# The front end of a four-stage diffusion backbone: raw inputs transposed first, three-product complex tables, one scan over all groups, adaLN work beside the gate

## The chip, the core and the metric

The kernel runs on one core of a Trainium2 chip. The metric is the device time of one execution in microseconds; lower is better. The shapes are fixed: 256 latent tokens, 256 context tokens, width 1024, float32.

## What is computed

Two trunk layers. Layer 0 mixes tokens by an S5 state-space mixer (64 groups of 16 channels, 64 complex states each, both directions) with a gated linear unit, then a dense SwiGLU (d_ff 2816). Layer 1 mixes by centred pooling, then runs a top-2-of-8 expert SwiGLU (d_ff 3584). Every sub-layer has a norm, a shift and a scale and a gate from a conditioning vector, and a residual. Only the latent stream is returned, so from the context only the S5 state at its end is needed.

```
for each direction (1 = reversed):
    lam_bar = exp(lam * step);  b_bar = ((lam_bar - 1) / lam) * b
    h_ctx  = recurrence(b_bar u_ctx)          # h[n] = lam_bar h[n-1] + (b_bar u)[n]
    h_lat  = recurrence(b_bar u_lat), started from the last context state
    y_lat += Re(c h_lat)
z = gelu(y_lat + d u_lat);  out = z * sigmoid(z @ glu_w + glu_b)
u = rms_norm(h) * gain * (1 + scale) + shift;   shift, scale, gate = silu(c) @ ada_w + ada_b
```

## The kernel before

Tokens lie in 32 chunks of 8. Inside a chunk the mixer is a 128x128 Toeplitz block per group, across chunks a recurrence in lam_bar to the 8th over 32 context and 32 latent chunks. The order of work is written out by hand: each engine has its own program (`block.sync`, `gpsimd`, `scalar`, `tensor`, `vector`), and semaphores tie them together. SP issues the large loads; ScalarE's queue issues the DRAM round trips.

- *Discretisation* (VectorE, L1112 to L1191): exp by a power series and 6 squarings, powers 0 to 8 of lam_bar, b_bar, and a version of it times lam_bar.
- *P and G tables.* `p_table` (L1193) is B times powers, 8 groups a batch, 8 batches, six instructions of 128x1024 each (complex product in four real ones and two sums); `g_table` is C times powers in the same six. GpSimd makes G tables 0 to 5 and P tables 4 and 5, VectorE the others. TensorE turns P (`p_transpose`, L786), ScalarE takes it out as E (`p_evac`, L471).
- *adaLN* (`ada`, L771): 48 units of 1 MB of `ada_w` (two layers, three parts, eight k), each four matmuls of 512 columns side by side, through a ring of three slots. `mod_add` adds the bias, `mod_out` writes the row to DRAM, from where it is read back broadcast.
- *Modulated input.* The tokens are modulated row-wise after part 0 (L1232 to L1238), transposed (L796), written to DRAM by ScalarE's queue (L484) and read back by channel (`U_in`, 16 transfers, L490).
- *States.* `e_matmul` (L810) gives the input of the recurrence, `e_evac` (L503, L506) stores it, `scan` (L1278, L1281, L1284) runs 62 steps for one half of the groups, then, at the end of the program's front, 62 for the other.
- *Kernels.* `kernels` (L833) makes the filter taps of 8 groups, `kernels_to_dram` (L512) and `toeplitz_in` (L522) turn them through DRAM into Toeplitz blocks, `inside` (L843) applies these, `from_states` (L855) adds what comes from the chunk states.
- *End of the mixer.* GELU, z through DRAM (L545, L602), transposes (L912), 32 gate matmuls (L924), sigmoid, residual, norm (L1355, L1356), transposes, and then the dense layer, whose first matmul is L940. Its weights are split into two parts, w_hi by ScalarE (L591) and w_lo by VectorE (L1365).

Of the kernel before, what the change touches and what calls it, by code (L numbers as in the profile page):

```python
# [18 lines left out]

# [25 lines left out]
NADA = 3  # L45
# [5 lines left out]
def build(nc, x_in, ctx_in, cond_in, ada_w, ada_b, norm_mix, norm_ffn, norm_final,  # L51
          lam_re, lam_im, log_step, b_re, b_im, c_re, c_im, d_skip, glu_w, glu_b,
          pool_w, pool_b, pool_scale, w_gate, w_up, w_down, router, e_gate, e_up, e_down,
          consts, pool_mat, out):
# [4 lines left out]
    mod_d = nc.dram_tensor("mod_scratch", (2, 2, NMOD * D), F32).ap()  # L59
# [6 lines left out]
    with ctx:  # L66
# [8 lines left out]
        def at(o, *dims, of=None):  # L75
# [3 lines left out]
            v = (of or mem)[:, o:o + n]  # L79
# [15 lines left out]
        era = [s5_mem]  # L95
# [9 lines left out]
        G_re = take(HG, CH, GW)  # L105
        G_nim = take(HG, CH, GW)
        E_off = o[0]
        E_sb = take(2, BG, 2, P)
        b_raw = at(E_off, 2, GROUPS, GW, of=s5_mem)
        e_off = o[0]  # L110
        e_sb = take(2 * NCH, 2, HG)
        bc = at(e_off, 4, D, of=s5_mem)
        U_off = o[0]
        U_sb = take(GROUPS, 2 * NCH)
        tmp = at(U_off, 32, GROUPS, of=s5_mem)
        M_off = o[0]
        M_sb = take(2, BG, P)
        S_rhs = take(2, HG, NCH)
        ut = at(M_off, 2, TT, D, of=s5_mem)
        P_re = take(BG, CH, GW)  # L120
        P_im = take(BG, CH, GW)
        C_sb = take(2, GROUPS, GW)
        Bp_sb = take(2, GROUPS, GW)
        Bb_sb = take(2, GROUPS + 1, GW)
        pw = take(4, GROUPS, CH)
        T_sb = take(4, 2, 240)
        T_mid = take(4, 2, GW)
        DU_off = o[0]

        y_in = take(BG, CH, GW)  # L130
        y_sb = take(CH, BG * GW)
        stage = at(DU_off, 4, 512, of=s5_mem)
        N_off = o[0]
        tmpP = take(BG, CH, GW)
        tmpG = take(BG, CH, GW)
        Npow = at(N_off, CH + 1, 2, GROUPS, of=s5_mem)
        LT = take(2, 2, GROUPS)
        sc4 = take(2, 2, HG)
        sc2 = take(2, HG)
        D_sb = take(GROUPS // 4)  # L140
        DD = take(GROUPS // 4, GW)
        adab = take(2, 512)
        mod_sb = take(512)
        cs = take(2, KT, 2)
        assert o[0] <= TOTAL - NADA * 2048, o[0]
        ring_a = at(TOTAL - NADA * 2048, NADA, 2048, of=s5_mem)

# [45 lines left out]
        ADA_UNITS = 2 * 3 * KT  # L193

# [38 lines left out]
        def _(sp):  # L233
            sp.dma_start(at(0, 4, P), consts).then_inc(S("consts_in"), 16)
            sp.dma_start(cs[:, 0], cond_in).then_inc(S("cond_in"), 16)
            for j, src in enumerate((lam_re, lam_im, log_step)):
                sp.dma_start(tmp[:, j], src).then_inc(S("lam_in"), 16)
# [68 lines left out]
        def _(pool):  # L306
# [23 lines left out]
            for b in range(4):  # L330
                g_table(b)
# [1259 lines left out]
```

## Time and profile before

| | |
|---|---|
| median of 3 runs (lowest to highest) | 1745.69 us (1739.82 to 1749.05) |
| the profiled execution | 1746.83 us |
| its span in the profile | 1745.3 us |
| TensorE, VectorE, ScalarE, GpSimd busy | 80%, 73%, 51%, 8% |
| mean granted TensorE clock | 0.883 of 2.4 GHz |

Times in the trace count from the start of the span. "Busy" is the time in which an engine executes something; the value in square brackets behind a timeline row is the idle time ahead of it and what ended that. A number of matmuls in a row counts records: a float32 matmul leaves two, a transpose one. An arrow names output and input; `s_mem` is the large SBUF area of the mixer, `common_mem` a smaller one, `late_mem` that of the later stages.

### The profile page before, as it was taken

The page shows a single profiled execution, that of the slowest core. Times are in us where ns is not written, and L with a number is a line of the kernel's source. Part 1 is how long each engine was busy: PE and PEld are TensorE (multiplying, and loading weights), DVE is VectorE, ACT ScalarE, POOL GpSimd, SP SyncE. Part 2 cuts the span into 40 slices and gives each one's busy share as a digit, 9 for nine tenths or more (in the row PEclk, how much of TensorE's full clock was granted, in tenths as well). Part 3 has the DMA queues.
Part 4 walks back from the last instruction along what each step waited for, and adds up shares of the span by engine and source line. Part 5 has one row for each costly group of instructions (what it writes and reads, how often), then busy time and mean ns, then how long its engine had stood idle before and what let it go on. Part 6 is the DMA issues. An engine that isn't in the chain of part 4 may idle for free.

```text
span 1745.3 us, 19100 instructions
## 1 busy us (share of the span) xinstructions
PE 1392.6 (80%) x7554; PEld 1122.9 (64%) x7554; DVE 1274.4 (73%) x1608; ACT 885.0 (51%) x704; POOL 140.3 (8%) x86
## 2 busy tenths in 40 slices
PE   3026656536499995569999999999999999999991
PEld 0014234413299994458888888888888888888881
DVE  8983657691545443639888888988988888888884
ACT  1012314211243331336777777776777767777771
POOL 2910227100000000010000000000000000000001
PEclk9557767666799997679999999999999999999996
DMA  9019874377865451239999999999999999999982
GB/s 351 19 61 168 293 181 182 120 174 250 352 261 196 170 213 74 108 147 385 380 381 385 366 401 379 361 407 373 376 391 370 394 374 366 407 374 365 382 316 86
DMA packets 96496, 494.70 MB, mean 283 GB/s; under 512 B 18864, under 2 KB 31152, under 8 KB 42896
## 3 DMA queue, kind: packets, MB, share of 16 engines
q1 hardware_dynamic: 65312, 448.18, 66.3%
q10 hardware_dynamic: 25568, 24.25, 6.6%
q0 software_dynamic: 5520, 20.97, 3.1%
q8 instruction: 62, 1.02, 0.2%
q14 instruction: 34, 0.28, 0.0%
HBM read 473.42 MB, written 19.96 MB: 283 GB/s over the span
## 4 chain that ended last, share of the span: by engine, by line
PE 74%; DVE 13%; DMA 6%; ACT 3%; ACTq 3%; issue 1%; POOL 0%; DVEq 0%; POOLq 0%; SPq 0%
PE bank L1031 12%; PE bank L1035 12%; PE bank L1032 12%; PE bank L1058 6%; PE bank L1059 6%; PE bank L1063 6%; PE bank L940 3%; PE bank L941 2%; PE bank L945 2%; DMA s_mem<-kernel_scratch 2%; PE bank L924 2%; PE bank L1043 1%; ACTq L490 1%; PE bank L843 1%; PE bank L967 1%; PE bank L968 1%
## 5 line engine op out<-in xcount | busy, mean ns | idle before, releaser
L1365 DVE TENSOR_TENSOR w_lo<-weight_ring,w_hi 128x2048 fp32r<-128x2048 f32 x369 | 824.1, 2286 | 76.7 <-ACT w_hi L591 76.1
L591 ACT ACTIVATE w_hi<-weight_ring 128x2048 fp32r<-128x2048 f32 x369 | 685.6, 1915 | 56.8 <-PE bank L1063 54.3
L1031 PE MATMUL bank<-w_hi,x_hi 128*128 128x512 f32 x896 | 355.9, 397 | 1.4 <-DVE x_lo L1484 1.4
L1032 PE MATMUL bank<-w_hi,x_lo 128*128 128x512 f32 x896 | 350.2, 391 | 0.0
L1035 PE MATMUL bank<-w_lo,x_hi 128*128 128x512 f32 x896 | 240.7, 391 | 1.2 <-DVE w_lo L1365 1.2
L1035 PEld LDWEIGHTS bank<-w_lo,x_hi 128*128 128x128 f32 x896 | 168.7, 188 | 36.9 <-DVE w_lo L1365 1.7
L1031 PEld LDWEIGHTS bank<-w_hi,x_hi 128*128 128x128 f32 x896 | 169.1, 189 | 36.0 <-DVE x_lo L1484 1.8
L1032 PEld LDWEIGHTS bank<-w_hi,x_lo 128*128 128x128 f32 x896 | 169.2, 189 | 33.4
L1058 PE MATMUL bank<-w_hi,h_hi 128*128 128x512 f32 x448 | 175.2, 391 | 1.4 <-DVE h_lo L1479 1.4
L1059 PE MATMUL bank<-w_hi,h_lo 128*128 128x512 f32 x448 | 174.4, 389 | 0.0
L701 ACT ACTIVATE late_mem<-bank 128x512 f32<-128x512 f32 x56 | 33.5, 598 | 189.5 <-PE bank L1035 189.5
L1063 PE MATMUL bank<-w_lo,h_hi 128*128 128x512 f32 x448 | 119.8, 389 | 0.0
L771 PE MATMUL bank<-s_mem 128*2 128x512 f32 x384 | 65.9, 805 | 57.9 <-DMA s_mem<-ada_w 57.1
L786 PE MATMUL bank<-common_mem,s_mem 128*128 128x128 f32 x128 | 26.5, 378 | 104.6 <-DVE s_mem L1205 86.7
L1058 PEld LDWEIGHTS bank<-w_hi,h_hi 128*128 128x128 f32 x448 | 84.1, 188 | 18.9 <-DVE h_lo L1479 1.6
L1063 PEld LDWEIGHTS bank<-w_lo,h_hi 128*128 128x128 f32 x448 | 84.1, 188 | 17.6
L1059 PEld LDWEIGHTS bank<-w_hi,h_lo 128*128 128x128 f32 x448 | 84.1, 188 | 17.2
L786 PEld LDWEIGHTS bank<-common_mem,s_mem 128*128 128x128 f32 x128 | 21.0, 195 | 112.1 <-DVE s_mem L1205 90.7
L940 PE MATMUL bank<-x_hi,w_hi 128*128 128x256 f32 x352 | 87.9, 289 | 1.4 <-DVE x_lo L1375 1.4
L941 PE MATMUL bank<-x_lo,w_hi 128*128 128x256 f32 x352 | 87.7, 288 | 0.0
L381 POOL DMA_DIRECT2D expert_rows<-late_mem x8 | 4.3, 538 | 948.6 <-ACT late_mem L716 948.6
L1479 DVE TENSOR_TENSOR h_lo<-bank,h_hi 128x512 fp32r<-128x512 f32 x56 | 38.7, 691 | 55.9 <-ACT h_hi L709 55.9
(249 smaller groups left out, 1524.0 us busy)
## 6 DMA issues: line engine op xcount, KB each, us to landing
weight_ring<-e_gate SPq DMA_DIRECT2D x112, 1024.0 KB, 7.3
weight_ring<-e_up SPq DMA_DIRECT2D x112, 1024.0 KB, 8.0
weight_ring<-e_down SPq DMA_DIRECT2D x112, 1024.0 KB, 7.1
s_mem<-ada_w SPq DMA_DIRECT2D x48, 1024.0 KB, 7.4
weight_ring<-w_gate SPq DMA_DIRECT2D x11, 1024.0 KB, 4.9
weight_ring<-w_up SPq DMA_DIRECT2D x11, 1024.0 KB, 5.8
weight_ring<-w_down SPq DMA_DIRECT2D x11, 1024.0 KB, 4.9
expert_rows<-late_mem POOLq DMA_DIRECT2D x1, 8192.0 KB, 24.3
```

The costliest lines, as they stand in the source:

```text
L591: nc.scalar.activation(w_hi[:, u % NPIECE], ring[:, u % NSLOT], ACT.Copy).then_inc(S("high"), 1)
L771: ins = mm(bank[n % 2][32 * q:32 * q + 2, :], cs[:, 1, k], ring_a[:, u % NADA, q * 512:(q + 1) * 512], start=k == 0, stop=k == KT - 1, til ...
L786: ins = tr(psum(2 + n % 2, 4, P)[:, i], t[:, g].rearrange("p k h -> p (k h)"), ident)
L940: mm(dst[f], wh[:, k, F[f]], x_hi[:, k], start=f == 0 and k == 0, stop=False)
L941: mm(dst[f], wh[:, k, F[f]], x_lo[:, k], start=False, stop=False)
L1031: mm(dst, x_hi[:, 4 * half + k, 0:P], wh[:, k], start=half == 0 and k == 0, stop=False)
L1032: mm(dst, x_lo[:, 4 * half + k, 0:P], wh[:, k], start=False, stop=False)
L1035: ins = mm(dst, x_hi[:, 4 * half + k, 0:P], wl[:, k], start=False, stop=half == 1 and k == 3)
L1058: mm(bank[4 + h][:, :], h_hi[:, 2 * half + f], wh[:, f, cols], start=c == 0 and half == 0 and f == 0, stop=False)
L1059: mm(bank[4 + h][:, :], h_lo[:, 2 * half + f], wh[:, f, cols], start=False, stop=False)
L1063: ins = mm(bank[4 + h][:, :], h_hi[:, 2 * half + f], wl[:, f, h * 512:h * 512 + 512], start=False, stop=c == NF1 - 1 and half == 1 and f == 1)
L1365: tt(w_lo[:, u % NPIECE], ring[:, u % NSLOT], w_hi[:, u % NPIECE].bitcast(F32), SUB).then_inc(S("low"), 1)
```

## The change

- Loads: step sizes and the raw x and ctx come first; C after the input matmuls; x is loaded again for the residual (its place holds C and Toeplitz blocks in the meantime).
- Input: ScalarE builds 4 diagonal matrices of the inverse norms; TensorE multiplies raw x and ctx by them, which transposes and normalises in one (`x_transpose`, 32 matmuls). Modulation then is one ScalarE instruction per 128 channels and stream, with per-partition scale and bias (`modulate`).
- Tables: a complex product from three real ones. E tables: K1 = (B_re − B_im) W_re, then two products and two sums; all 8 on VectorE. G tables keep the three products apart (3 instructions of 128x1024), and TensorE adds them in PSUM: 48 matmuls per batch in `kernels` instead of 32, 256 in all in `from_states` instead of 128.
- Scan: one, for all 64 groups, after all eight e_matmul batches. The context's last state comes from a tree of pairwise combinations; the latent part takes 31 steps of three instructions.
- `inside` and `from_states` accumulate in the same banks, GELU reads these; `y_out` and `inside_out` go.
- adaLN: the bias is added by TensorE; ring of four slots for the first 8 units, then two. 17 of 48 units come after y, 13 of them between the gate matmuls. Biases, modulation rows and the kernels are moved by GpSimd's queue, the U loads by SP's.

```diff
-NADA = 3
+NADA = 4
+NRING = 2
@@ sync
+            ada_load(0, KT)
+            sp.wait_ge(S("xn_pe"), KT)
+            for j, src in enumerate((c_re, c_im)):
+                sp.dma_start(C_sb[:, j], src).then_inc(S("c_in"), 16)
...
+            ada_load(KT, 31)
...
+            sp.wait_ge(S("m_done"), 8)
+            sp.dma_start(glu_sb[:, 0:KT - 1], glu_v[:, 0:KT - 1]).then_inc(S("glu_in"), 16)
+            sp.wait_ge(S("mod_out"), 128)
+            sp.dma_start(glu_sb[:, KT - 1:KT], glu_v[:, KT - 1:KT]).then_inc(S("glu_in"), 16)
+            sp.dma_start(hlat, x_in.rearrange("(t p) n -> p t n", p=P)).then_inc(S("x_again"), 16)
+            ada_load(31, ADA_UNITS)
@@ gpsimd
-            for b in range(4):
-                g_table(b)
...
+            def kernels_to_dram(h):
+
+                pool.wait_ge(S("T_ready"), 4 * (h + 1))
+                for q in range(4):
+                    pool.dma_start(t_d[h * HG + q:(h + 1) * HG:4].rearrange("m h n -> h m n"),
+                                   T_sb[32 * q:32 * q + GW].rearrange("p b j n -> p (b j) n")).then_inc(S("t_out"), 16)
...
+            kernels_to_dram(0)
+            mod_out(1)
+            bias_in(2)
@@ scalar
+                for k in range(KT):
+                    for s in range(2):
+                        v = xnT[:, k].rearrange("p (b s a) -> p b s a", b=CH, s=2)[:, :, s]
+                        nc.scalar.activation(v, v, ACT.Identity, bias=mod_shift[:, k, 1 - s:2 - s],
+                                             scale=mod_scale[:, k, 1 - s:2 - s]).then_inc(S("u_mod"), 1)
...
+            xn_evac()
+            act.wait_ge(S("pow_ready"), 1)
+            powers_out(pwE, Npow[:, 1:CH + 1, 0], "W_out")
...
+            mod_evac(0)
+            modulate()
+            for b in range(6):
+                E_evac(b)
             e_evac(0)
...
+            mod_evac(1)
+            kernels_evac(4)
+            kernels_evac(5)
             toeplitz_in(0)
+            kernels_evac(6)
+            kernels_evac(7)
+            start_states(1, 0, 1)
+            toeplitz_in(1)
+            mod_evac(2)
             toeplitz_in(2)
+            start_states(2, 1, 16)
+            toeplitz_in(3)
@@ tensor
+                        ins = mm(psum(2 + k % 2, 4, P)[:, i], src[:, i % 2, k * P:(k + 1) * P], diag[:, d], start=True, stop=True)
...
+            for j in range(4):
                 t, c = j // 2, j % 2
...
                 ins.then_inc(S("glu_pe"), 1)
+                ada(35 + 3 * j, 38 + 3 * j)
+            ada(47, ADA_UNITS)
@@ vector
+            for b in range(8):
+                tt(K1, over(B_dif, b), by(pwE, 0, b), MUL)
...
+                link(tt(E_re, over(B_nim, b), by(pwE, 1, b), MUL))
+                tt(E_re, E_re, K1, ADD).then_inc(S("E_re"), 1)
...
+                link(tt(E_im, over(B_re, b), by(pwE, 2, b), MUL))
+                tt(E_im, E_im, K1, SUB).then_inc(S("E_im"), 1)
...
+            for a in range(1, NCH):
+                i = NCH - 1 + a
+                prev = h0 if a == 1 else e_sb[:, i - 1]
+                link(tt(sc, prev.unsqueeze(2).to_broadcast([P, 2, 2, GROUPS]), LT, MUL))
+                link(tt(sc[:, 0], sc[:, 0], e_sb[:, i], ADD))
+                ins = tt(e_sb[:, i], sc[:, 0], sc[:, 1], ADD)
+                link(ins)
+                if a in (15, 27, 31):
+                    dve.sem_inc(S("states"), 1)
```

TensorE around the end of the mixer, before: the last Toeplitz part, the states, z transposes, gate matmuls, and the transposes ahead of the dense layer.

```order
L843 MATMUL bank<-s_mem 32x128 x16
L771 MATMUL bank<-s_mem 2x512 x20
L843 MATMUL bank<-s_mem 32x128 x16
L855 MATMUL bank<-s_mem 32x128 x64
L912 MATMUL bank<-common_mem,late_mem 128x128 x16
L924 MATMUL bank<-glu_sb,late_mem 128x512 x32
L912 MATMUL bank<-common_mem,late_mem 128x128 x16
```

The same place in the changed program (L836 is an adaLN unit, 4 matmuls; L846 the bias of a part; L922 is `inside`, L933 `from_states`, L978 the z transposes, L989 the gate matmuls).

```order
L922 MATMUL bank<-s_mem 32x128 x8
L836 MATMUL bank<-s_mem,common_mem 2x512 x8
L933 MATMUL bank<-s_mem 32x128 x256
L836 MATMUL bank<-s_mem,common_mem 2x512 x4
L846 MATMUL bank<-s_mem,common_mem 2x512 x4
L836 MATMUL bank<-s_mem,common_mem 2x512 x12
L978 MATMUL bank<-common_mem,late_mem 128x128 x16
L989 MATMUL bank<-glu_sb,late_mem 128x512 x8
L836 MATMUL bank<-s_mem,common_mem 2x512 x12
L989 MATMUL bank<-glu_sb,late_mem 128x512 x8
L836 MATMUL bank<-s_mem,common_mem 2x512 x8
L846 MATMUL bank<-s_mem,common_mem 2x512 x4
```

Both halves of the states now stand at one place, and adaLN units stand behind y and between the four groups of gate matmuls. (What follows these rows goes on in the same way.)

TensorE earlier, where the kernels and the Toeplitz part stand in the changed program (L890 is e_matmul, L907 `kernels`; a row of 96 is two batches of 48).

```order
L890 MATMUL bank<-s_mem 128x64 x32
L836 MATMUL bank<-s_mem,common_mem 2x512 x4
L907 MATMUL bank<-s_mem 32x128 x96
L836 MATMUL bank<-s_mem,common_mem 2x512 x8
L907 MATMUL bank<-s_mem 32x128 x96
L836 MATMUL bank<-s_mem,common_mem 2x512 x8
```

All kernels now stand behind all eight e_matmul batches (L890); before, four of them stood ahead of these.

## Rows read from the trace of the kernel before

**Rows 1.** Windows by stage: stretch, its length, then busy (count) per engine, clock, DMA share, GB/s

```profile
52.00:92.00 40.00, 0.00 (x0) 0.00 (x0) 39.42 (x15) 0.20 (x1) 39.14 (x14) 0.50 0.00 0
...
479.00:1745.00 1266.00, 1174.16 (x5762) 994.14 (x5760) 958.74 (x603) 782.49 (x562) 16.33 (x24) 0.96 0.81 317
```

**Rows 2.** Timeline, end of the mixer

```profile
418.07 3.77 PE L912 MATMUL bank<-common_mem,late_mem 128*128 128x128 f32 x16 [11.53 <-DMA late_mem<-z_scratch]
...
422.53 29.61 PE L924 MATMUL bank<-glu_sb,late_mem 128*128 128x512 f32 x64 [0.69 <-ACT late_mem L611]
...
453.44 3.69 ACT L591 ACTIVATE w_hi<-weight_ring 128x2048 fp32r<-128x2048 f32 x2
...
469.86 1.97 PE L912 MATMUL bank<-common_mem,late_mem 128*128 128x128 f32 x8 [17.72 <-DVEq L1357]
...
478.43 0.58 PE L940 MATMUL bank<-x_hi,w_hi 128*128 128x256 f32 x1 [1.41 <-DVE x_lo L1375]
```

**Rows 3.** Timeline, 43 to 97 us: start, duration, engine, line, operation, out<-in

```profile
43.44 1.90 DVE L1174 TENSOR_TENSOR s_mem<-s_mem 128x64 f32<-128x64 f32 x1
...
47.14 0.21 DVE L1176 TENSOR_TENSOR s_mem<-s_mem 128x64 f32<-128x64 f32 x1
...
84.82 2.83 DVE L1191 TENSOR_TENSOR s_mem<-s_mem 128x1024 f32<-128x1024 f32 x1
86.65 2.78 POOL L323 TENSOR_TENSOR s_mem<-s_mem 128x1024 f32<-128x1024 f32 x1
...
94.09 1.22 DVE L1202 TENSOR_TENSOR s_mem<-s_mem 128x1024 f32<-128x1024 f32 x1
```

**Rows 4.** Chain of waits: start, duration, what

```profile
194.58 9.65 DMA kernel_scratch<-s_mem
...
210.83 18.28 DMA s_mem<-kernel_scratch
...
348.55 2.03 PE bank L833 x64
...
366.52 8.57 DMA s_mem<-kernel_scratch
...
383.77 13.46 DMA s_mem<-kernel_scratch
...
403.04 3.51 PE bank L855 x119
```

**Rows 5.** Groups by form up to 478 us: count, busy us, mean ns

```profile
L1278 DVE TENSOR_TENSOR s_mem<-s_mem 128x64 f32<-128x64 f32 x248 | 44.1, 219 | 21.7 <-ACT s_mem L506 21.7
...
L843 PE MATMUL bank<-s_mem 128*32 128x128 f32 x128 | 21.9, 389 | 34.0 <-DMA s_mem<-kernel_scratch 34.0
...
L471 ACT ACTIVATE s_mem<-bank 128x512 f32<-128x512 f32 x32 | 18.3, 596 | 114.1 <-issue 61.2 <-PE bank L786 52.8
```

**Rows 6.** Timeline from the start

```profile
5.84 0.23 DVE L1115 SCALAR_TENSOR_TENSOR s_mem<-s_mem 128x64 f32<-128x64 f32 x1
...
19.08 1.89 PE L771 MATMUL bank<-s_mem 128*2 128x512 f32 x8 [19.08 <-DMA s_mem<-ada_w]
...
21.52 1.89 PE L771 MATMUL bank<-s_mem 128*2 128x512 f32 x8 [0.55 <-DMA s_mem<-ada_w]
...
27.28 0.23 DVE L1153 COPY s_mem<-s_mem 128x128 f32<-128x128 f32 x1
```

**Rows 7.** Timeline, 142 to 200 us

```profile
142.02 1.15 PE L833 MATMUL bank<-s_mem 64*32 64x128 f32 x64 [1.37 <-DVE s_mem L1259]
...
188.85 1.06 ACT L503 ACTIVATE s_mem<-bank 64x512 f32<-64x512 f32 x1
...
196.79 0.35 DVE L1278 TENSOR_TENSOR s_mem<-s_mem 128x64 f32<-128x64 f32 x2
...
197.51 0.35 DVE L1278 TENSOR_TENSOR s_mem<-s_mem 128x64 f32<-128x64 f32 x2
```

**Rows 8.** Where `ada_w` loads (L250) landed; they are 48

```profile
DMA to landing us min/median/max: 4.7/7.4/16.2
```

More of the change, by code:

```diff
@@ new lines, in ada_load @@
+            def ada_load(first, last):
+                for u in range(first, last):
+                    l, r, k = u // (3 * KT), u // KT % 3, u % KT
+                    slot, loads = ada_slot(u)
+                    if u >= NADA:
+                        sp.wait_ge(S("ada_used"), u - (NADA if u < KT else NRING) + 1)
+                    sp.dma_start(ring_a[slot], ada_w[l, k * P:(k + 1) * P, r * 2048:(r + 1) * 2048]).then_inc(ada_full[slot], 16)
+            ada_load(0, KT)
+            sp.wait_ge(S("xn_pe"), KT)
@@ L358, in _ @@
+            for b in range(4, 8):
+                kernels_sum(b)
+            kernels_to_dram(1)
+            mod_out(2)
+            for n in range(3, 6):
+                bias_in(n)
+                mod_out(n)
             zeros = xT[:, 0:4].rearrange("p k n -> p (k n)")
@@ L508, in kernels_to_dram @@
[L508 to L520 removed]
+                        copy(dst[64:P, :, :, s * NCH:(s + 1) * NCH], back, "e_out")
@@ L897, in _ @@
-            ada(40, 43)
-            inside(4)
-            inside(5)
-            ada(43, 48)
-            inside(6)
-            inside(7)
+            pe.wait_ge(S("ident_in"), 16)
+            ada(0, 4)
+            x_transpose()
+            ada(4, 8)
+            mod_transpose()
+            for b in range(6):
+                E_transpose(b)
+            e_matmul(0)
+            E_transpose(6)
+            e_matmul(1)
+            E_transpose(7)
+            for b in range(2, 8):
+                e_matmul(b)
+                if b % 2:
+                    ada(8 + b // 2 - 1, 8 + b // 2)
@@ L903, in _ @@
+            u = 11
+            for b in range(0, 8, 2):
+                kernels(b)
+                kernels(b + 1)
+                ada(u, u + 2)
+                u += 2
+            ada(u, u + 3)
+            u += 3
+            for b in range(8):
+                inside(b)
+                if b < 7:
+                    ada(u, u + 1)
+                    u += 1
+            ada(u, 31)
+            from_states(0)
             from_states(1)
-            def transpose_rows(src, done, read, base):
+            ada(31, 35)
@@ L908, in transpose_rows @@
+            def transpose_rows(src, done, read, base, first=0):
                 for j in range(4):
@@ new lines, in _ @@
+            tt(V_tab, V_tab, V_part, ADD).then_inc(S("V_ready"), 1)
+            dve.wait_ge(S("V_ready"), 1)
+            for (rows, re), (_, im) in zip(halves(V_tab[:, :, 0]), halves(V_tab[:, :, 1])):
+                by_k = [pwG[rows, j].rearrange("p g k -> p k g") for j in range(3)]
+                tt(by_k[1], im, re, SUB)
+                link(stt(by_k[2], re, -1.0, im, MUL, SUB))
+            dve.wait_ge(S("c_in"), 32)
+            link(tt(C_sum, C_sb[:, 0], C_sb[:, 1], ADD))
+            dve.wait_ge(S("V_out"), 2)
```

880 lines of the change are left out of this document (394 added, 486 removed).

## Prediction

> **What bounds the kernel now.** I read the page first, then the windows by stage, which split the span in two [rows 1]: from 479 us on TensorE is busy for 1174 of 1266 us at a mean clock of 0.96, while the 479 us before hold all of the change and little TensorE work (no matmul at all from 52 to 92 us). So what counts is when the dense layer's first matmul starts; before, at 478.43 us [rows 2]. What follows is the same code, and I take its 1745.3 − 478.4 = 1266.9 us over unchanged.
>
> The chain of waits then shows what the front end consists of. First VectorE, together with GpSimd: with both at work a tensor_tensor of 128x1024 takes 2.83 us, with GpSimd idle 1.22, and one of 128x64 takes 1.90 instead of 0.21 [rows 3]. Then round trips through DRAM: 9.65 us to write the filter kernels, 18.28, 8.57 and 13.46 us to read them back as Toeplitz blocks [rows 4]. Then two recurrences of 62 steps of three pairs, 248 instructions of each of three kinds [rows 5]; work of both halves interleaved with them; and the end, z through DRAM, 29.6 us of gate matmuls, norm, first matmul [rows 2].
>
> **The change, part by part**, as a timeline of the new program; times are us from the start.
>
> *Power series.* The step sizes load first (VectorE starts at 4.3; before 5.8 [rows 6]). Before, 50 linked instructions of 64 to 256 columns made the series and the squarings, and it had its powers at 27.3 [rows 6], 21.4 us after it began. Now each round has an instruction or two less (5 rounds of the series instead of 6); by the spacing of such rows 16.7 us: powers at 21.
>
> *Raw input.* The input no longer waits for the modulation, but its matmuls stand behind four adaLN units on TensorE. A unit (1 MB) came every 2.45 us [rows 6]; with 3.2 MB ahead of it instead of 4.4 the fourth has landed at 23 and is used at 25. The 32 matmuls with the scaled diagonal follow, in 8 groups: ScalarE's copy of 128x512, 0.60 us [rows 5], with both handshakes makes about 1.05 per group, the first two slower at the low clock: 36. ScalarE is in order, so its two copies of the powers come behind: 38. VectorE had them ready at 21 and waits 12 us in between: the first loss.
>
> *E tables.* Five instructions a table for six, of 1.22 us [rows 3], since GpSimd has no tables any more: 6.1 us, eight of them 49. ScalarE does the modulation (adaLN sum at 40.5; 16 instructions of 128x256 at 0.35, as a 128x512 takes 0.60 [rows 5]) until 50 before it takes out the first table: 5 us of stall in VectorE, and 2 more where two groups' e_matmul stand between tables 5 and 7. End of E: 95.
>
> *G tables.* 10 us of small instructions and V, then 24 products without a link, 3.5 us a table: 106 to 134. Beside them ScalarE empties e banks, per batch two times 1.06 for one direction [rows 7] and as much again for the other, 4.27 us; six batches end at 131. Hidden both ways.
>
> *Scan.* Twelve whole-width instructions of 1.22, twelve shorter, and four squarings of the step matrix: 25 us. Then 31 steps of 256, 128 and 128 columns, linked: 0.46 + 0.32 + 0.32 = 1.10 us, 34 us in all. VectorE ends at 193; before, 2 x 62 steps at 0.72 us [rows 7], 90 us. But after its first result, at 159, nobody waits for it: TensorE and the DMAs are later.
>
> *Kernels and Toeplitz.* 48 matmuls a batch instead of 32. 32 took 1.15 us at the high clock and 2.03 at the low one [rows 4, 7]; TensorE comes to them from a busy stretch with little idle between, so 1.73. From 131: batches 0 to 3 and four units to 143; GpSimd's sums for them, held up beside the scan, to 146; the write as before, 11 us, 157. Batches 4 and 5 wait in ScalarE for it, so batches 6 and 7 run from 158 to 164. The first Toeplitz read is issued at 159, but the first `inside` starts at 179, behind five units on a ring of two slots. `inside` is 3.1 us a batch at the low clock (8 matmuls, 0.39 each [rows 5]), a unit 1.9 [rows 6]. Four Toeplitz reads as before; two buffers hide the second, but the third is issued at 192 (ScalarE waits for the sum of part 2) and the fourth behind ScalarE's 7 us of starting states, at 203. Issues of 3.5 us with the 8.57 or 13.46 us behind them [rows 4] make 12 to 17 us, so they land at 206 and 218: `inside` ends at 227, two more units 231.
>
> *From the states.* 256 matmuls in place of 128; four run beside each other, a quad at 0.39 us as in `inside`, or at 3.51 / 16 = 0.22 us at the high clock [rows 4]: 64 quads, a quarter of them slow: 16 us, 247.
>
> *The end.* TensorE sat idle for 11.53 us between the states and the z transposes [rows 2], 1.3 of it VectorE's additions of y, which vanish: 10 us. Unit 31's bias row is loaded only after y is done, and units 33 and 34 follow: TensorE is free at 261. Transposes 4.4. Gate matmuls: 9.0 + 3 x 6.85. Between them stand three units each time: two lie in the ring, the third was issued when the first was used and lands after at least 4.7 us [rows 8]: 6.9 us a block, of which three lie ahead of the last gate matmul. **This is where the change pays back: 21 us**, TensorE 316 instead of 295. And SP loads the dense weights only behind unit 47 and pool_w: by 2.5 us a MB the first lands at 330, the second at 333. ScalarE splits both (1.9 us each [rows 2]) before it squares the residual, so the norm waits 9 us more than it did: u1 at 344, first matmul 8.6 us later [rows 2]: **353**. The last units and their bias rows lie below this.
>
> Sum: 353 against 478.4, 125 us less. The profiled execution took 1746.83 us, so 1621.8; the median of three is 1745.7, 1.1 below it, and my handshakes are rounded down more often than up. I say **1622**.
>
> **Where rule and row part.** The change moves the kernel writes and the modulation rows to GpSimd's queue, beside the scan. In the rows a GpSimd instruction and VectorE's of the same time stretch to the same 2.8 us [rows 3]: each waits for the other. If an issue waits like that for one 128x1024 instruction of 1.22 us, the eight issues of the two kernel writes cost up to 10 us, in my range. The Trainium skill ("SBUF — State Buffer", § A bandwidth-pool intuition that's wrong and § Who interferes with whom) says instead that tensor_tensor leaves descriptor writing alone and that copies and tensor_scalar from SBUF to SBUF block it. By it the tree's eight short copies and scalings would cost under 2 us and the sum would stay at 1622. No run here shows it yet.
>
> **Rivals.**
> *Colder and later (0.17).* TensorE ran batches 4 to 7 of `kernels` at the low clock, though two thirds busy (2.03 us every 2.9 [rows 4]). If the new batches do too, they cost 8 x 1.22 = 10 us more, the 256 matmuls up to 9; units landing in the median 7.4 us [rows 8] instead of 4.8 add 2.6 in each of three blocks, 8; two reads at the longest 18.3 [rows 4] another 8. Together 35: 1657. For it: the gaps on the Toeplitz reads. Against: the batches now follow each other.
> *Faster (0.16).* The reads land in the shortest time I find (12 us), the clock is high in `inside` and for the 256 matmuls: −7, −12, −5: 1598.
> *The tables do not get faster (0.03).* If 2.83 us belonged to the broadcasting shape and not to GpSimd, 40 + 24 instructions cost 1.6 more each: +103, 1725. Against it stands the row of 1.22 at the same line form with GpSimd idle [rows 3].
> *Slower than before (0.04): the ring of two.* 37 units go through two slots after 131, two per round trip. If a landing is long, units set the pace of TensorE's stream, and `inside`, the states and the gate matmuls queue behind them. Each us of landing beyond 5 costs up to half a us a unit, 18 us in all. At 11.9 us in the mean the 125 us are used up; at 14 the time is 1622 + 9 x 18 = 1784. The longest single landing was 16.2, the median 7.4, but those stood in a queue of three [rows 8]; for it speaks that glu_w, z rows and adaLN rows now share the DMAs with them.
>
> **How the numbers follow.** Forecast as worked out, within some 20 us: 0.60. The cases on the fast side reach to 1596; on the slow side the range takes in the cold case: 1596 to 1662. Outside lie the two last rivals and the tails, 0.15 or so. A change of 0.5%, 9 us, is about what a measurement here can tell from none. Faster: 0.60 + 0.17 + 0.16 and the tables' case at 1725 (over 9 us faster, 0.02 of its 0.03) less 0.01 for the unforeseen: 0.94; within: 0.02; slower: 0.04.
>
> **What would show it.** First matmul of the dense layer at 335 to 370 us; 128x1024 instructions at 1.2 us throughout and no GpSimd table; VectorE idle for 10 to 15 us ahead of the E tables; scan over before the last `inside`; `inside` waiting for DMA in its third and fourth pair; blocks of near 7 us between the four groups of gate matmuls; weight splits waiting for their DMA; after that point 1267 us. I am wrong if the stretch behind the first dense matmul moves by over 5 us, if the scan ends last, or if TensorE waits longer for adaLN units than for Toeplitz blocks before the gate.

## Result and profile after

The changed kernel took 1663.15 us in the median of 4 runs (1660.49 to 1668.63); the kernel before, 1743.36 us (4 runs). The ratio is 0.9541, 95% interval 0.9503 to 0.9579: faster by 80 us, where I had said 124 us faster with a range that ended 1.2 us below the measured time. The direction was right, a third of the gain was missing.

Windows of the changed kernel, answering to [rows 1] (stretch, length, busy time and count of TensorE, its weight loads, VectorE, ScalarE, GpSimd, then granted clock, DMA share, GB/s):

```profile
104.00:151.00 47.00, 47.00 (x219) 41.76 (x218) 29.41 (x27) 27.59 (x39) 2.25 (x4) 0.50 0.14 46
182.00:208.00 26.00, 9.39 (x47) 0.71 (x41) 23.50 (x71) 2.31 (x10) 3.30 (x8) 0.50 1.08 248
208.00:258.00 50.00, 26.28 (x212) 17.40 (x211) 5.60 (x17) 17.90 (x14) 1.97 (x4) 0.77 0.94 241
281.00:308.00 27.00, 11.38 (x56) 3.58 (x48) 0.00 (x0) 4.03 (x7) 6.06 (x12) 0.68 0.87 314
308.00:363.00 55.00, 43.62 (x144) 14.94 (x144) 3.30 (x4) 3.66 (x5) 4.00 (x8) 0.88 0.50 181
```

The first row has no gap on TensorE at all, at the lower of its two clocks (0.50, 1.2 GHz), while the DMAs stand almost idle. In the second and third the DMAs are full and TensorE is half idle. In the last, the gate matmuls, neither is full.

The timeline of the changed kernel at the same places as [rows 2, 3, 6], line numbers of the new kernel: L1256 to L1261 are the E tables, L890 `e_matmul`, L836 an adaLN unit, L907 `kernels`, L922 `inside`, L989 the gate matmuls, L1008 the first dense matmul.

```profile
20.28 0.69 DVE L1224 TENSOR_TENSOR s_mem<-s_mem 128x512 f32<-128x512 f32 x1
36.99 1.22 DVE L1251 TENSOR_TENSOR s_mem<-s_mem 128x1024 f32<-128x1024 f32 x1 [10.57 <-ACT s_mem L465]
52.71 1.23 DVE L1260 TENSOR_TENSOR s_mem<-s_mem 128x1024 f32<-128x1024 f32 x1 [6.05 <-PE bank L878]
94.29 1.23 DVE L1261 TENSOR_TENSOR s_mem<-s_mem 128x1024 f32<-128x1024 f32 x1
...
135.58 13.92 PE L890 MATMUL bank<-s_mem 128*128 128x64 f32 x64
149.42 1.88 PE L836 MATMUL bank<-s_mem,common_mem 128*2 128x512 f32 x8
151.24 3.63 PE L907 MATMUL bank<-s_mem 64*32 64x128 f32 x165
...
208.03 3.41 PE L922 MATMUL bank<-common_mem,s_mem 128*32 128x128 f32 x15
238.63 3.41 PE L922 MATMUL bank<-common_mem,s_mem 128*32 128x128 f32 x15 [13.78 <-DMA common_mem<-kernel_scratch]
...
288.43 1.88 PE L846 MATMUL bank<-s_mem,common_mem 2*2 2x512 f32 x8 [6.68 <-DMA s_mem<-ada_b]
301.93 1.89 PE L836 MATMUL bank<-s_mem,common_mem 128*2 128x512 f32 x8 [8.28 <-DMA s_mem<-ada_w]
303.75 3.58 PE L978 MATMUL bank<-common_mem,late_mem 128*128 128x128 f32 x16
...
315.08 1.90 PE L836 MATMUL bank<-s_mem,common_mem 128*2 128x512 f32 x16
321.01 1.89 PE L836 MATMUL bank<-s_mem,common_mem 128*2 128x512 f32 x8 [4.04 <-DMA s_mem<-ada_w]
354.13 9.14 PE L989 MATMUL bank<-glu_sb,late_mem 128*128 128x512 f32 x16
...
400.32 0.58 PE L1008 MATMUL bank<-x_hi,w_hi 128*128 128x256 f32 x1 [1.41 <-DVE x_lo L1395]
```

And the adaLN loads (L281), answering to [rows 8]: who waited for them, and how long from issue to landing.

```profile
PE bank L836: 74.6, 21
DMA to landing us min/median/max: 4.7/7.6/18.6
```

My timeline against this one, in us from the start:

| | said | measured | error | grown by |
|---|---|---|---|---|
| powers ready | 21 | 21.0 | 0 | |
| E tables end | 95 | 95.5 | +1 | |
| `kernels` may start on TensorE | 131 | 151.2 | +20 | **+20** |
| first Toeplitz read issued | 159 | 174.8 | +16 | −4 |
| first `inside` | 179 | 208.0 | +29 | **+13** |
| last `inside` ends | 227 | 250.9 | +24 | −5 |
| y done | 247 | 280.9 | +34 | **+10** |
| TensorE free for z | 261 | 303.8 | +43 | **+9** |
| last gate matmul ends | 316 | 363.3 | +47 | +4 |
| first dense matmul | 353 | 400.3 | +47 | 0 |
| from there to the end | 1266.9 | 1266.8 | 0 | |

The profiled execution took 1668.63 us, 5.5 above the median. Two things went wrong: 20 us in one stretch before 151 us, and 27 us in pieces behind it, at nearly each of which TensorE waits for a DMA. How long a unit took from issue to landing differed by stage; here for the loads issued from 182 to 208 us, from 258 to 303 us, and from 308 to 363 us:

```profile
s_mem<-ada_w SPq DMA_DIRECT2D x4, 1024.0 KB, 10.1
s_mem<-ada_w SPq DMA_DIRECT2D x4, 1024.0 KB, 11.0
s_mem<-ada_w SPq DMA_DIRECT2D x9, 1024.0 KB, 4.9
```

In the last stretch the median is what the prediction took; in the two before it is over twice that. (Of the units behind y, nine lie between the four gate groups and the last four follow the last group.)

The first theory (A) is that TensorE's own time for the state contributions at the low clock was the missed term. The rival (B) is that the landings of the adaLN units, two in flight, decide the rest and would have absorbed the first loss.

### The profile page after: what moved, and what is told of

It is laid out like the page before. It is cut to its first block, busy times and chain, and to the rows that moved or that the text cites. A ratio compares the mean times of both kernels' runs of the same rounds, so it can differ in the third digit from the quotient of the medians.

```text
span 1667.1 us, 19636 instructions
## 1 busy us (share of the span) xinstructions
PE 1427.5 (86%) x8150; PEld 1155.1 (69%) x8150; DVE 1149.7 (69%) x935; ACT 910.5 (55%) x770; POOL 57.6 (3%) x98
## 4 chain that ended last, share of the span: by engine, by line
PE 81%; DMA 8%; DVE 6%; ACT 2%; issue 1%; SPq 1%; POOL 0%; ACTq 0%; DVEq 0%; POOLq 0%
PE bank L1100 12%; PE bank L1104 12%; PE bank L1101 12%; PE bank L1127 6%; PE bank L1128 6%; PE bank L1132 6%; DMA s_mem<-ada_w 6%; PE bank L890 3%; PE bank L1008 3%; PE bank L1009 3%; PE bank L1013 3%; PE bank L836 2%; PE bank L989 2%; PE bank L1112 1%; PE bank L1035 1%; PE bank L1036 1%
## 5 line engine op out<-in xcount | busy, mean ns | idle before, releaser
L465 ACT ACTIVATE s_mem<-bank 128x512 f32<-128x512 f32 (+5 forms) x119 | 66.3, 603 | 149.7 <-PE bank L846 69.1
L836 PE MATMUL bank<-s_mem,common_mem 128*2 128x512 f32 x384 | 67.0, 779 | 74.6 <-DMA s_mem<-ada_w 74.6
L1008 PE MATMUL bank<-x_hi,w_hi 128*128 128x256 f32 x352 | 87.8, 288 | 1.4 <-DVE x_lo L1395 1.4
L836 PEld LDWEIGHTS bank<-s_mem,common_mem 128*2 128x2 f32 x384 | 7.3, 84 | 110.9 <-DMA s_mem<-ada_w 76.5
L1008 PEld LDWEIGHTS bank<-x_hi,w_hi 128*128 128x128 f32 x352 | 69.4, 197 | 2.2 <-DVE x_lo L1395 1.8
```

The source lines that it names most:

```text
L465: nc.scalar.activation(dst, src, ACT.Copy).then_inc(S(name), n)
L836: ins = mm(bank[n % 2][32 * q:32 * q + 2, :], cs[:, 1, k], ring_a[slot][:, q * 512:(q + 1) * 512], start=k == 0, stop=False, tile_position ...
L1008: mm(dst[f], wh[:, k, F[f]], x_hi[:, k], start=f == 0 and k == 0, stop=False)
```

## Experiments

**half_e: half of the state contributions.**

```
-                    for i in range(8):
+                    for i in range(0, 8, 1 if b < 2 else 2):
```

> Leaves out every second matmul of the state contributions in groups 2 to 7 (96 of 256 instructions), so what TensorE does there is 3.5 us a group instead of 6.9; the output is not the reference's. Theory A (TensorE at the low clock was the missed term: 6.9 us a group against the 4.27 us of ScalarE that I had booked): the first kernels matmul starts at 132 to 136 us instead of 151.2, and the first dense matmul 15 to 20 us earlier than 400.3. Theory B (the adaLN units with their ring of two set TensorE's pace behind that place anyway): kernels start as early, but the first dense matmul moves by less than 8 us, the units' waits grow by the rest. Theory C (VectorE's G tables or ScalarE's copies held that stretch): kernels start within 4 us of 151.

1646.71 us (1646.15 to 1648.16), ratio 0.9444 (0.9420 to 0.9468): 16.4 us under the changed kernel. The last group ended at 132.5 us, 17 us sooner, and the first dense matmul came at 379.3, 21 us sooner (the profiled execution of the changed kernel stands 5.5 us above its median, so the medians' 16.4 is the better number). Timeline of this run:

```profile
124.22 3.68 PE L890 MATMUL bank<-s_mem 128*128 128x64 f32 x16
128.48 4.03 PE L890 MATMUL bank<-s_mem 128*128 128x64 f32 x16 [0.58 <-ACT s_mem L465]
132.44 1.88 PE L836 MATMUL bank<-s_mem,common_mem 128*2 128x512 f32 x8
134.25 2.01 PE L907 MATMUL bank<-s_mem 64*32 64x128 f32 x80
```

Now TensorE waits for ScalarE's copies (L465) between the groups, as I had drawn it. Theory A holds for the first 20 us, and what is won there reaches the end undiminished: C falls, and B's claim that the units would absorb a gain of this size falls too.

**small_units: the units' loads cut to an eighth.**

```
+                    n = 2048 if u < KT else 256
-  ring_a[slot], ada_w[l, k * P:(k + 1) * P, r * 2048:(r + 1) * 2048]
+  ring_a[slot][:, 0:n], ada_w[l, k * P:(k + 1) * P, r * 2048:r * 2048 + n]
```

> Loads only 256 of the 2048 columns of adaLN units 8 to 47 (128 KB instead of 1 MB each); the rest of a slot keeps old data, so the modulation is wrong; TensorE's work is the same. Theory B (landings of units are on the path behind 151 us): the chain of the changed kernel shows some 85 us of waits for units from 151 to 372 us; with landings of 2 to 3 us instead of 5 to 10, and the Toeplitz reads alone on the DMAs, the first dense matmul comes at 335 to 350 us instead of 400. Theory A (only the low clock before 151 was missed, the units stand beside other waits): 385 to 400 us.

1613.03 us (1594.58 to 1617.60), ratio 0.9252 (0.9228 to 0.9275): 50 us less, so B is right about the size of the units' bill. The run takes seven eighths of these bytes off the DMAs, so it does not tell the wait for the ring from the crowding of the Toeplitz reads and z beside it (ring4_gates does, for the stretch behind y). In the profiled run the first dense matmul came at 325.8 us, sooner than expected; the four longer runs would put it at 344 to 349, an estimate from their times. Five runs gave 1594.58 and four times 1612.68 to 1617.60; the fastest, which is the profiled one, had a mean granted clock of 0.927, the others 0.915 or 0.916. Its windows and timeline show where:

```profile
105.00:133.00 28.00, 25.73 (x213) 23.00 (x215) 27.27 (x25) 26.18 (x36) 2.25 (x4) 0.97 0.04 11
```

```profile
115.20 3.79 PE L891 MATMUL bank<-s_mem 128*128 128x64 f32 x32
119.52 4.09 PE L891 MATMUL bank<-s_mem 128*128 128x64 f32 x32 [0.53 <-ACT s_mem L466]
123.54 1.04 PE L837 MATMUL bank<-s_mem,common_mem 128*2 128x512 f32 x8
128.83 4.07 PE L891 MATMUL bank<-s_mem 128*128 128x64 f32 x32 [0.53 <-ACT s_mem L466]
```

TensorE's instructions up to here are those of the changed kernel, but the clock went to 1.00 at some 106 us and stayed: six groups and the two units between them took 28 us instead of 45, paced by ScalarE, and ended at 132.9. I had said 131. So the prediction's stretch exists; the profiled execution of the changed kernel ran it at the low clock, and by their times most others did too. This is an observation that no experiment was aimed at, and it is the best evidence for A. Two other kernels show such a single run: powers_early 1649.56 at a clock of 0.910 among 1661.94 to 1669.80 at 0.899 or 0.900, weights_first 1639.34 at 0.912 among 1653.30 to 1655.52 at 0.898 to 0.902. half_e, which hardly depends on it, spread over 2 us. The mean clock by itself shows no such thing, though: of the executions of the kernel before, those at 0.910 to 0.915 (1743.31, 1744.67, 1745.70, 1747.60 us) took no less than those at 0.882 to 0.891, and of these few single runs only the one of small_units was profiled.

**kernels_between and heater: can other work raise the clock?** The first moves two batches of `kernels` between the groups, the second adds 96 matmuls of that form ahead of group 2.

```
                 if b % 2:
                     ada(8 + b // 2 - 1, 8 + b // 2)
+                if b == 3:
+                    kernels(0)
+                if b == 5:
+                    kernels(1)
```

> Issues the kernels matmuls of batch 0 behind group 3 of the state contributions and those of batch 1 behind group 5, instead of behind group 7; same work. In the changed kernel TensorE is busy without a gap from 104 to 151 us at a granted clock of 0.50, and the clock is 1.00 some 2.3 us into the kernels matmuls. If it is the kind of work that the clock follows, groups 4 and 5 run in 3.5 to 4.3 us instead of 6.9, groups 6 and 7 perhaps too, and the last group ends 6 to 12 us earlier, the first dense matmul 5 to 12 us. If the kernels matmuls there stay at the low clock or the clock falls back at once, nothing changes in the end (within 3 us).

1664.15 us (1662.93 to 1665.77), ratio 0.9543 (0.9518 to 0.9568): no change. The last group ended at 146.6 us, 3 sooner; the clock was 0.97 from 125 to 130 us, behind batch 0, and 0.50 from 130 to 135. With two batches of `kernels` already done TensorE stood 7 us ahead at 148 us, but it waited 3.49 us for a unit, and the next batches started at 155.4, 2.8 us sooner than in the changed kernel. A gain of this size the units did swallow for the most part, as B said; half_e's 17 us they did not.

```
+            for j in range(2):
+                for f, lhs in enumerate((B_dif, B_nim, B_re)):
+                    for n in range(16):
...
+                        mm(psum(4 + d, 4, P)[32 * q:32 * q + 32, 2 * j + n // 8],
...
             for b in range(2, 8):
                 e_matmul(b)
```

> Adds 96 matmuls of the form of the kernels batches, whose results nobody reads, ahead of group 2 of the state contributions, where the granted clock was 0.50. They cost 3 to 5 us there. If the clock rises during them, as it did 2.3 us into the kernels matmuls, and then stays up, the six groups take 28 us as in the profiled run of small_units instead of 45, and the first dense matmul comes 10 to 14 us earlier. If it falls back within a group, as behind batch 0 in kernels_between, the end is 0 to 4 us later.

1666.62 us (1664.41 to 1672.21), ratio 0.9567 (0.9543 to 0.9591): no gain. Timeline of this run:

```profile
103.90 4.90 PE L955 MATMUL bank<-s_mem 64*32 64x128 f32 x192 [0.69 <-ACT s_mem L465]
108.73 3.79 PE L890 MATMUL bank<-s_mem 128*128 128x64 f32 x32
...
118.04 3.79 PE L890 MATMUL bank<-s_mem 128*128 128x64 f32 x32
122.37 5.19 PE L890 MATMUL bank<-s_mem 128*128 128x64 f32 x32 [0.54 <-ACT s_mem L465]
127.49 1.89 PE L836 MATMUL bank<-s_mem,common_mem 128*2 128x512 f32 x8
129.31 13.92 PE L890 MATMUL bank<-s_mem 128*128 128x64 f32 x64
```

The clock did rise, three and a half groups ran fast, then it fell (1.00 from 124 to 125 us with TensorE 0.89 busy, 0.54 in the next), and the rest ran as before: six groups in 34.5 us instead of 45, less 4.9 us for the heater; 5.6 us were left of it in the trace and nothing in the median. This execution was the fastest of the four; whether the clock rose in the others is not shown. Neither outcome that I wrote down came exactly. The clock rose during the added work, but it did not stay up.

**powers_early: the "first loss".** ScalarE's `powers_out` and the negation of B, each with its wait, move ahead of `xn_evac()`.

> ScalarE copies the powers out and negates B before it empties the banks of the raw input, so VectorE's wait of 10.6 us ahead of the E tables goes. My prediction called this wait the first loss. Theory 1 (it was one): all tables, and the first dense matmul, come 6 to 10 us earlier. Theory 2 (the second table waits for banks that ScalarE empties only behind the modulation, at 50 us, whatever VectorE did before): the third table starts at 55 us as before, VectorE's wait only moves behind the second table, and the first dense matmul stays at 400 within 3 us.

1662.98 us (1649.56 to 1669.80), ratio 0.9524 (0.9467 to 0.9582): within the interval of no change. Timeline of VectorE in this run:

```profile
26.63 1.23 DVE L1251 TENSOR_TENSOR s_mem<-s_mem 128x1024 f32<-128x1024 f32 x1
...
40.77 1.22 DVE L1256 TENSOR_TENSOR s_mem<-s_mem 128x1024 f32<-128x1024 f32 x1 [6.87 <-PE bank L878]
...
52.64 1.23 DVE L1260 TENSOR_TENSOR s_mem<-s_mem 128x1024 f32<-128x1024 f32 x1 [9.39 <-PE bank L878]
```

The tables start 10.4 us sooner and L1260 of the second table at 52.64 instead of 52.71: most of the wait only moved. Theory 2 holds for the start of the third table (55.16 against 55.23). The last table ends 3.1 us sooner (92.4 against 95.5), since the later stall shrank, and the first dense matmul came at 396.1, 4.2 us sooner than in the trace of the changed kernel; as that one stands 5.5 us above its median and this one 1.0 above its own, nothing is left of it, and the medians differ by 0.2.

**weights_first.** The loads of the first two dense weights go ahead of units 44 to 47, their splits ahead of the last sigmoid.

```
-            ada_load(31, ADA_UNITS)
+            ada_load(31, 44)
+            sp.dma_start(ring[:, 0], w_gate[0]).then_inc(full[0], 16)
+            sp.dma_start(ring[:, 1], w_up[0]).then_inc(full[1], 16)
+            ada_load(44, ADA_UNITS)
...
+                if j == 3:
+                    ffn_high("gate", 0)
+                    ffn_high("up", 0)
                 act.wait_ge(S("gate_in"), j + 1)
```

> SyncE issues the first two dense weight loads ahead of adaLN units 44 to 47, and ScalarE splits them ahead of its last sigmoid instead of behind all of them. The prediction booked 9 us for norms that wait for these splits; in the changed kernel VectorE is idle for 12.05 us ahead of the norm, 2.1 of them squares. If the term is right the first squares follow the last addition at once, and the first dense matmul comes 8 to 11 us after less: 35 to 39 us behind the last gate matmul becomes 25 to 29. If instead the last units or the bank of the sixth modulation row hold that place, under 3 us.

1653.40 us (1639.34 to 1655.52), ratio 0.9457 (0.9401 to 0.9514). From the last gate matmul to the first dense one it took 26.3 us (359.6 to 385.9) instead of 37.0: the term, booked at 9, is worth 9.8 in the median and 10.7 in the trace.

**ring4_gates: four slots behind y.**

```
+            if u >= 31:
+                slot = (3, 2, 4, 5)[(u - 31) % 4]
...
+                    if u in (33, 34):
+                        sp.wait_ge(S("y_done"), 2)
+                    elif u >= NADA:
+                        sp.wait_ge(S("ada_used"), u - (NADA if u < KT or u > 34 else NRING) + 1)
```

> Units from 33 on go through four slots instead of two; the two new slots lie where the tables were, free once y is done. Theory 'latency' (the three blocks between the gate matmuls are long because the third unit is issued only when the first is used, and the DMAs are half idle there, share 0.50): the waits of 4.0 to 4.1 us in each block go, and the last gate matmul ends 10 to 14 us earlier. Theory 'bandwidth' (1 MB units cannot come faster than about every 2.6 us whatever the ring): the stretch is bound by 12 units x 2.6 = 31 us, which is under the 55 us that it takes, so the same 10 to 14 us; but the unit that stood 8.3 us ahead of the z transposes then arrives no sooner. Theory 'other' (waits move to another place): under 5 us.

1640.44 us (1639.87 to 1641.87), ratio 0.9413 (0.9374 to 0.9451): 22.7 us less, twice what I expected. Timeline of this run:

```profile
298.59 3.77 PE L984 MATMUL bank<-common_mem,late_mem 128*128 128x128 f32 x16 [7.36 <-DMA late_mem<-z_scratch]
303.05 9.53 PE L995 MATMUL bank<-glu_sb,late_mem 128*128 128x512 f32 x16 [0.69 <-ACT late_mem L675]
312.51 2.76 PE L842 MATMUL bank<-s_mem,common_mem 128*2 128x512 f32 x24
315.20 7.13 PE L995 MATMUL bank<-glu_sb,late_mem 128*128 128x512 f32 x16
```

A block of three units takes 2.7 us instead of 7.75 in the changed kernel (315.08 to 322.83), where its third unit alone was waited for 4.04 us; the three blocks take 9.2 us instead of 22.6. The clock gives most of the rest: with no waits the later gate groups take 7.13 us each, where they took 7.73, 8.83 and 9.14 (the first one was slower, 9.53 instead of 7.13). The gates end at 342.9 after 39.9 us instead of 55.3, and since the last units and the weights behind them also come earlier, 7.2 more are won up to the dense layer (29.8 instead of 37.0). Ahead of the z transposes only the name of the wait changed: z now lands last.

**units_in_e** and **inside_first: the stretch of the Toeplitz reads.** The first puts a unit behind each of the eight groups of contributions (8 instead of 3). The second:

```
-            ada(u, u + 3)
-            u += 3
             for b in range(8):
                 inside(b)
-                if b < 7:
-                    ada(u, u + 1)
-                    u += 1
+                n = (0, 3, 1, 1, 1, 1, 1, 0)[b]
+                ada(u, u + n)
+                u += n
...
-            mod_evac(2)
             toeplitz_in(2)
+            mod_evac(2)
```

> Eight adaLN units instead of three stand between the state contributions (to 151 us), where the DMAs are idle (share 0.14), and five fewer between the kernels matmuls and the first `inside`. Price: 5 x 1.9 us on TensorE, so the last group ends at 158 to 160 instead of 149.5. If landings beside the Toeplitz reads are what holds `inside` back (units 18 to 22 came every 5 to 7.7 us), `inside` starts at 195 to 200 instead of 208, and the end moves by 5 to 12 us to the early side. If the Toeplitz reads themselves land no sooner, `inside` waits for them and the end is within 3 us, or 5 later.

1658.45 us (1650.16 to 1661.76), ratio 0.9497 (0.9451 to 0.9543), 4.7 less than the changed kernel, with intervals that overlap: no gain is shown at the end. `inside` started at 196.4, 11.6 us sooner, and ended at 244.3, 6.6 sooner: in between it waited 9.25 us for the fourth read. The last group ended at 148.0, not at 158 to 160: the clock was 1.00 from 92 to 108 us, at the same place as in combined, which has the same order there.

> The first two batches of `inside` go ahead of adaLN units 19 to 21, and ScalarE issues the third Toeplitz read ahead of the copy of the third modulation row. In the changed kernel `inside` started at 208.0 though the first read was issued at 174.8, and the third read was issued at 215.9 and landed in 18.1 us. If the units held the reads back, `inside` starts at 188 to 195, the third read is issued near 200, the last `inside` ends 8 to 15 us earlier than 250.9 and the end moves by 6 to 12 us. If the DMAs are simply full in that stretch (share 0.94 to 1.08), the same bytes land by the same time and the end moves by less than 4 us.

1666.65 us (1661.88 to 1672.04), ratio 0.9555 (0.9525 to 0.9584): no gain. `inside` started at 190.3 and the third read was issued at 200.8, both 15 to 18 us sooner, as the first theory said; but the fourth read now stood behind the third modulation row on ScalarE, whose sum came at 220.8, and the three units that had been put off were waited for ahead of y: 277.6 for y done instead of 280.9. The order of units and reads moves the waits about; what the DMAs owe there (share 0.94 to 1.08) stays.

**bias_early.** `bias_in(3)` waits for the kernels' writes instead of y, and writes where their rows were.

> GpSimd loads the bias row of unit 31 into the place of the kernels' rows once these are written (at 192 us) instead of behind y. In the changed kernel TensorE waits 6.68 us for it at 281.7 and then 8.28 us for unit 34, and is free for the z transposes at 303.8, where I had said 261 + the delay it inherited (295). If the bias row is on the path, TensorE is free for z 6 to 8 us sooner and the first dense matmul comes 5 to 8 us earlier. If z's way through DRAM (read issued at 289, landing 4 to 8 us later) or the landings of units 33 and 34 hold that place, the wait only changes its name and the end moves by less than 3 us.

1664.52 us (1658.05 to 1669.39), ratio 0.9532 (0.9506 to 0.9558): nothing. TensorE had its bias row at once and was through with unit 34 at 290.7, and then waited 8.56 us for z: y done at 279.2, z usable at 299.3. z's way through DRAM holds this place. Timeline of this run:

```profile
299.31 3.78 PE L978 MATMUL bank<-common_mem,late_mem 128*128 128x128 f32 x16 [8.56 <-DMA late_mem<-z_scratch]
```

**copies_beside: the rule weighed in the prediction.** Ahead of the scan VectorE copies 128x1024 elements onto themselves 50 times.

```
+            for n in range(50):
+                link(V.tensor_copy(e_sb[:, 0:8], e_sb[:, 0:8]))
```

> VectorE copies 128x1024 elements of the contributions onto themselves 50 times ahead of the scan, so that GpSimd issues the first kernel writes and the modulation row beside copies and not beside tensor_tensor. In the changed kernel four issues beside tensor_tensor took 2.22 us and four beside an idle VectorE 2.05. By the rule of the Trainium skill (copies from SBUF to SBUF block descriptor writing on GpSimd's queue) four issues should now take 4 us or more and land later by as much; by the row alone (an issue waits for nothing on VectorE) 2.0 to 2.3 us. The scan starts some 30 to 60 us later whatever holds.

A single run, 1678.08 us. The scan started at 189.4 us instead of 153.1, and 36 us more on VectorE came with 15 more in the end. What this delays is the scan's first result too: ScalarE waited 29.86 us for it and issued the second Toeplitz read behind it at 214.4 instead of 182.4, for which TensorE then waited 16.98 us. The prediction's "nobody waits for it" was said of what follows that first result; this run delays both, so it does not measure that slack. GpSimd's issues in the changed kernel, beside VectorE's tensor_tensor of 128x1024 (at 165.99) and of the scan's steps (at 184.12):

```profile
165.99 2.22 POOL L387 DMA_DIRECT2D kernel_scratch<-s_mem  x4 [0.30 <-POOL s_mem L381]
184.12 2.18 POOL L387 DMA_DIRECT2D kernel_scratch<-s_mem  x4 [0.30 <-POOL s_mem L381]
```

and beside the copies:

```profile
162.04 2.69 POOL L387 DMA_DIRECT2D kernel_scratch<-s_mem  x4 [0.30 <-POOL s_mem L381]
174.69 3.13 POOL L372 DMA_DIRECT2D mod_scratch<-s_mem  x4 [9.95 <-ACT s_mem L465]
177.81 2.92 POOL L364 DMA_DIRECT2D s_mem<-ada_b  x4
```

Beside tensor_tensor an issue takes 0.49 to 0.55 us (four of L372 at 174.28 us took 1.97, and 1.95 beside an idle VectorE at 294.33; no kernel write, L387, stands beside an idle one); beside copies of 0.75 us each it takes 0.67 to 0.78. The Trainium skill ("SBUF — State Buffer", § A bandwidth-pool intuition that's wrong and § Who interferes with whom) says that copies hold up descriptor writing, and tensor_tensor does not. By sign the run agrees with both. But my threshold of 4 us for four issues was not reached: compared line by line, the copies cost 0.1 to 0.3 us an issue. For the sum of the prediction, which stayed at nothing for this, the row was enough.

**combined.** weights_first, ring4_gates, units_in_e, inside_first and bias_early together, and VectorE adds the gate bias of group j + 1 ahead of the residual sums of group j:

```
+            gate_add(0)
             for j in range(4):
+                if j < 3:
+                    gate_add(j + 1)
```

> Weights first, four slots for the units behind y, eight units among the state contributions, the first two `inside` ahead of units, the bias row early, and VectorE's gate additions interleaved with the sums of the residual (3 x 2.2 us that now stand behind the last gate matmul). Added up from the single runs: 22.7 for the slots, 3.5 more for the weights, 5 for the units, 5 to 7 for the additions, 0 to 12 for `inside`: 1615 to 1628 us in all. If these waits cover each other the time stays above 1632.

1620.64 us (1617.82 to 1627.65, 5 runs), ratio 0.9293 (0.9273 to 0.9313): 42.5 us under the changed kernel and 124 under the one before it in these runs (1744.98). It gets what the prediction had promised for the change, by other means. Last gate matmul at 338.5, first dense matmul at 360.2. What is left ahead of the z transposes in this run:

```profile
294.37 3.77 PE L985 MATMUL bank<-common_mem,late_mem 128*128 128x128 f32 x16 [13.97 <-DMA late_mem<-z_scratch]
```

## Why the prediction was wrong, step by step

*Powers, E tables, modulation.* Right within 1 us at both ends, and 128x1024 instructions did take 1.22 us. But "the first loss" was misread: VectorE's 10.6 us wait ahead of the tables (12 said) was for the most part slack, since the second table has to wait for ScalarE to finish the modulation whatever comes ahead (powers_early). The sum was right because it used the stall behind it too.

*"Beside them ScalarE empties e banks ... 4.27 us; six batches end at 131. Hidden both ways."* **This step failed, by 20 us in the trace; half_e got 16.4 of them back in the median.** I priced the consumer of the banks and never their producer. A group of `e_matmul` takes TensorE 6.9 to 7.1 us at the low clock (0.50), 3.8 at the high one (1.00); both stood in the trace of before, which I had not read at that line:

```profile
172.23 3.79 PE L810 MATMUL bank<-s_mem 128*128 128x64 f32 x32
...
332.34 7.09 PE L810 MATMUL bank<-s_mem 128*128 128x64 f32 x32
```

At the high clock ScalarE's pace decides and my number comes out (132.9 in small_units); at the low one TensorE's does. The rival "colder and later" put its 10 us on the `kernels` batches and its 9 on the 256 matmuls, and none on this work, so the range ended too soon: with these 20 us the colder case would have stood at 1677, above the measured time.

*Kernels.* From 151.2 to 182.3, 31 us, where I had 33: right, at the high clock for the most part.

*Toeplitz and `inside`.* The first `inside` behind five units: the place was right, the pace not. **Here the landing was mis-sized.** I took 1.9 us a unit there and 4.7 to 4.8 for a landing, the shortest of [rows 8], whose median was 7.4; the loads issued there landed in 10.1 in the median, and units came every 4.5 to 7.7 us while the DMAs were full: 13 us more. units_in_e takes 11.6 away at that place. 5 came back, since only the third pair of `inside` waited for its read (13.78 us) and the fourth, which I had also made wait, did not.

*From the states.* 22.2 us instead of 16, of which 4.0 are gaps without a releaser and 18.1 matmuls, against 14.8 at the pace of its fastest piece (128 records in 3.70 us, at a granted clock of 1.00; the other two pieces had 0.77 and 0.71); TensorE also waited 5.34 us for a unit ahead of them. No run isolates this.

*To the z transposes.* 22.8 us instead of 14. I booked the bias row and the units and said nothing new of z; bias_early shows that z's own trip, 20.1 us beside the units, holds the place.

*Pay-back between the gates.* Said 21 us in three blocks, measured 7.75, 7.1 and 7.8, 22.6 together. Right, as the landings were here (4.9 in the median). What was missed is that the pauses also cost clock: the last group took 9.14 us at a granted clock of 0.78, where ring4_gates has 7.13 at 1.00.

*Dense weights.* Said 9 us, worth 9.8 in the medians (weights_first). Right.

*The rivals.* The ring of two was priced at up to 18 us for each us of landing beyond 5, against 1784 for landings of 14. The median landing was 7.6, and the part of the miss behind 151 us is 27 us: the rival's mechanism was at work, at the near end of its scale, in a case where I had given the forecast a landing that no row's median supported. The tables' rival, the faster case and a time above the old one did not come. The stretch behind the first dense matmul stayed (1266.8), the scan did not end last.

So one of the three signs that I had named for being wrong did occur: ahead of the gate TensorE waited longer for units than for Toeplitz blocks, 40.1 us against 13.8, even without the 18.4 us for the first landings (16.1 more came behind, 74.6 in all).

## What to carry to other kernels

When two engines hand banks to each other, price both of them at both clocks before saying that one hides the other; the rival "colder" has to go over every TensorE stretch, not only those where a cold row came to mind. Price a transfer by the landings of a stretch as crowded as the one it will stand in (here 10 to 11 us beside other traffic, 4.9 without), and a ring of two by at least half a landing per unit. And a wait in front of an engine is a loss only if the next thing behind it does not wait for something later anyway.

## What the hardware showed that I had not expected

TensorE was busy without a gap for 47 us and stayed at 1.2 GHz (104 to 151 us, clock 0.50, the state contributions). The same instructions ran at 2.4 GHz for nearly all of 28 us in the profiled execution of small_units, worth 17 us or 1% of the whole kernel. The clock rose during matmuls of another form (0.90 at 153.2 to 154.2 us in the changed kernel, 1.00 behind the heater), and in the heater's run it fell again among the state contributions, at 125 us. But it also rose where no such matmuls stood ahead: at 106 us in small_units and at 91 us in units_in_e and combined. So the form of the work does not explain it, and what decides between the two levels is open. Three single runs lie 14 to 19 us under the median of the others, each with a mean clock some 0.01 above theirs; that fits a stretch like this one at the other level, but two of the three were not profiled, and the executions of the kernel before show that a higher mean clock need not go with a shorter time.
